# Reordering the start of a decoder-block kernel: w_in behind the modulation's row blocks, the first mixer ahead of scale2, the second mixer in FFN steps 0 to 7

## The edit

It changes orders and waits; all the transfers and all the products stay. In the start, w_in is issued once six w_ada blocks have been multiplied, and the gate's blocks once the first half of w_in has landed; TensorE takes the gate's four products together, behind the first mixer's stage 6. VectorE does the first mixer's stages 10 and 11 ahead of scale2's eight passes, which used to stand in front of them. Each pass writes its sum over the row it has just read instead of over row 0, so a row's place is free once the next pass has read it: the first and third chunk of w_fc1 wait for passes (5 and 13) and no longer for a reduction. The second tile's mixer has its stage 1 and 3 done ahead of the FFN, and its other stages in steps 0, 1, 2, 4, 6, 7, 13, 14, 15 of tile 0, as against 4, 5, 6, 8, 10, 11, 13, 14, 15. All later tiles keep their steps.

```diff
+STEADY = {3: 3, 4: 4, 5: 5, 6: 6, 8: 8, 10: 10, 11: 11, 13: 13, 14: 14, 15: 15}
+FIRST = {0: 4, 1: 5, 2: 6, 4: 8, 6: 10, 7: 11, 13: 13, 14: 14, 15: 15}
+
+def stage(i, jp):
+    return (FIRST if i == 0 else STEADY).get(jp, 0)
...
 def sp_late(e, v, j):
...
-            elif slot < 8:
-                e.wait_ge(S["d_unit"], 8 + 2 * slot + 2)
+            elif slot == 2:
+                e.wait_ge(S["d_unit"], 15)
+            elif slot == 3:
+                e.wait_ge(S["p_red"], 2)
...
 def sync_program(e):
...
+            e.wait_ge(S["l_win0"], 16)
             for n in range(8, NB):
                 sp_ada(e, n)
...
         def pool_fc1(e, c):
 
-            e.wait_ge(S["p_red"], 1 if c < 2 else c)
+            if c % 2 == 0:
+                e.wait_ge(S["d_unit"], 5 if c == 0 else 13)
+            else:
+                e.wait_ge(S["p_red"], c)
...
 def gpsimd_program(e):
...
+            e.wait_ge(S["p_ada"], 6)
             for hh in range(2):
                 e.dma_start(out=w_in_sb[:, hh * 4:(hh + 1) * 4, 0:1024],
                             in_=win_v[:, hh * 4:(hh + 1) * 4, :]).then_inc(S["l_win%d" % hh], 16)
-            e.wait_ge(S["p_ada"], 7)
             e.dma_start(out=w_out_sb[:], ...)
...
                     if i + 1 < NT:
-                        pool_mix(e, i + 1, jp)
+                        pool_mix(e, i + 1, stage(i, jp))
...
 def pe_late(e, v):
 
             e.wait_ge(S["d_unit"], 8 * v + 8)
-            acc = unit(v, 0 if v < 2 else 7)
+            acc = unit(v, 7)
...
-                e.wait_ge(S["a_t2"], 1)
-                e.wait_ge(S["d_t2"], 1)
+                e.wait_ge(S["a_vg"], 4)
...
 def tensor_program(e):
...
             pe_mix(e, 0, 4)
-            e.wait_ge(S["d_scb"], 8)
-            pe_ada(e, 8)
             e.wait_ge(S["d_fold"], 32)
             e.wait_ge(S["l_win0"], 16)
             e.wait_ge(S["l_win1"], 16)
             pe_mix(e, 0, 5)
             pe_mix(e, 0, 6)
-            for n in range(9, 11):
+            e.wait_ge(S["d_scb"], 8)
+            for n in range(8, 11):
                 pe_ada(e, n)
...
-                        pe_mix(e, i + 1, jp)
+                        pe_mix(e, i + 1, stage(i, jp))
...
 def scalar_program(e):
...
-            for m in range(1, 16):
...
-                act_mix(e, 0, m)
+            act_mix(e, 0, 1)
+            act_mix(e, 0, 3)
...
+            act_mix(e, 0, 11)
+            act_mix(e, 1, 1)
+            act_mix(e, 0, 13)
+            act_mix(e, 0, 14)
+            e.wait_ge(S["d_mc"], 4)
+            act_mix(e, 0, 15)
+            act_mix(e, 1, 3)
...
 def dve_late(e, v, ks):
...
-                e.scalar_tensor_tensor(out=unit(v, 0 if v < 2 else k), in0=unit(v, k), scalar=scv[:, k:k + 1],
-                                       in1=unit(v, 0 if v < 2 else k - 1), op0=ALU.mult, op1=ALU.add).then_inc(S["d_unit"], 1)
+                e.scalar_tensor_tensor(out=unit(v, k), in0=unit(v, k), scalar=scv[:, k:k + 1],
+                                       in1=unit(v, k - 1), op0=ALU.mult, op1=ALU.add).then_inc(S["d_unit"], 1)
...
 def vector_program(e):
...
             dve_ada(e, 11)
-            dve_late(e, 0, range(8))
             e.wait_ge(S["d_gp"], 4)
             dve_mix(e, step, 0, 10)
             dve_mix(e, step, 0, 11)
-            dve_late(e, 1, range(4))
+            dve_late(e, 0, range(8))
+            dve_mix(e, step, 1, 1)
             dve_mix(e, step, 0, 13)
             dve_mix(e, step, 0, 14)
-            dve_late(e, 1, range(4, 8))
+            dve_late(e, 1, range(8))
             dve_modulation(e, 1)
             e.wait_ge(S["d_mc"], 4)
             dve_mix(e, step, 0, 15)
+            dve_mix(e, step, 1, 3)
...
```

More of the change, by code:

```diff
@@ L674, in act_mix @@
                     elif i + 1 < NT:
-                        e.wait_ge(S["a_sq1"], 2 * i + (4 if i > 0 else 2))
+                        e.wait_ge(S["a_sq1"], 2 * i + 4)
                     e.activation(out=junk[:, 0:2, :].rearrange("p a c -> p (a c)"), in_=xs(slot, s), func=AF.Square,
@@ L687, in scalar_program @@
             e.wait_ge(S["g_init"], 2)
-            for m in range(1, 16):
[L689 to L694, removed]
-                act_mix(e, 0, m)
+            act_mix(e, 0, 1)
+            act_mix(e, 0, 3)
+            e.wait_ge(S["d_wm"], 1)
+            e.activation(out=wsp_sb[:].rearrange("p h t -> p (h t)"), in_=vg[:, 0, :],
+                         func=AF.Identity).then_inc(S["a_wsp"], 1)
+            e.wait_ge(S["d_mc"], 2)
+            act_mix(e, 0, 4)
+            act_mix(e, 0, 5)
+            act_mix(e, 0, 6)
+            act_mix(e, 0, 10)
+            act_mix(e, 0, 11)
[5 more added lines that the diff above has]
+            act_mix(e, 1, 3)
             for i in range(NT):
@@ L702, in scalar_program @@
                     e.activation(out=rl[:, jp % 2, :], in_=ps[:, FB[jp % 2], :], func=AF.Relu).then_inc(S["a_relu"], 1)
-                    if i + 1 < NT and (jp > 1 or i == 0):
-                        act_mix(e, i + 1, jp)
+                    if i + 1 < NT:
+                        act_mix(e, i + 1, stage(i, jp))
                     if jp == 12 and i + 2 < NT:
@@ L997, in vector_program @@
                 for jp in range(16):
-                    if i + 1 < NT and (jp > 1 or i == 0):
-                        dve_mix(e, step, i + 1, jp)
+                    if i + 1 < NT:
+                        dve_mix(e, step, i + 1, stage(i, jp))
                     if i == 0 and jp == 1:
```

## The computation

```python
mod = silu(c) @ w_ada + b_ada          # w_ada 1024 x 6144; c is one vector per sequence
shift1, scale1, gate1, shift2, scale2, gate2 = split(mod, 6)

h = rms_norm(x, norm1_pre) * (1 + scale1) + shift1
z = h @ w_in                           # 1024 x 1536
y_a = spatial_gating(z[..., :1024])    # gelu, layer norm, 128 x 128 causal mix per chunk and head
y_b = multiscale_pool(z[..., 1024:])   # trailing means of 2, 4, 8, 16 tokens, per-group projection
mix = concat([y_a, y_b]) @ w_out       # 1024 x 1024
x = x + gate1 * rms_norm(mix, norm1_post)

h = rms_norm(x, norm2_pre) * (1 + scale2) + shift2
f = square(relu(h @ w_fc1)) @ w_fc2    # 1024 x 4096, 4096 x 1024
x = x + gate2 * rms_norm(f, norm2_post)
```

## Where the time went without the edit

| what | value |
|---|---|
| time, median of 3 runs | 1370.82 us (1369.88 to 1371.85) |
| profiled execution: time; span of its slowest core | 1373.77 us; 1371.9 us |
| spans of the 8 cores | 1361.6 to 1371.9 us |
| TensorE busy | 1285.6 us, 94% |
| VectorE, ScalarE, GpSimd busy | 713.0, 514.2, 358.1 us |
| product with w_in for one tile (L409, L419, L425) | 64 matmuls of 277 ns or less, 16 of 386 ns |
| product with w_out for one tile (L445) | 32 matmuls of 390 ns |
| one FFN step (L587, L465) | 16 matmuls of 275 ns and 8 of 383 ns, overlapped |

### Its profile

The page is one execution under the profiler, slowest core; times in us unless marked ns, Lnnn a source line. Parts: engine busy times, 40 slices in busy tenths (PEclk is TensorE's granted clock), DMA queues, the critical chain, the costliest instruction groups (busy, mean ns, idle before and its releaser), DMA issues.

```text
span 1371.9 us, 26775 instructions; the slowest of 8 cores (1361.6 to 1371.9 us)
## 1 busy us (share of the span) xinstructions
PE 1285.6 (94%) x8734; PEld 858.4 (63%) x8878; DVE 713.0 (52%) x1910; ACT 514.2 (37%) x1123; POOL 358.1 (26%) x360
## 2 busy tenths in 40 slices
PE   4793589999999999999999999999999999999996
PEld 1361355766667676767666676767676666767674
DVE  1257434556465565646464655556464647465421
ACT  0121222525353443434353535334343525353321
POOL 1000223434333233222222221232222322222231
PEclk9885678999999999999999999999999999999998
DMA  9998997999778575535354354435353543534352
GB/s 221 298 287 206 214 167 118 171 168 166 172 154 193 158 188 154 158 121 170 123 145 148 124 156 136 149 116 174 107 165 123 157 136 125 168 124 124 124 172 105
DMA packets 89755, 219.03 MB, mean 160 GB/s; under 512 B 5906, under 2 KB 6162, under 8 KB 85780
## 3 DMA queue, kind: packets, MB, share of 16 engines
q1 hardware_dynamic: 72180, 174.16, 39.6%
q0 software_dynamic: 17440, 43.16, 20.7%
HBM read 235.29 MB, written 25.17 MB: 190 GB/s over the span
## 4 chain that ended last, share of the span: by engine, by line
PE 89%; DMA 6%; DVE 2%; issue 2%; SPq 0%; DVEq 0%; ACT 0%; POOL 0%; ACTq 0%; POOLq 0%
PE ps L587 32%; PE ps L465 31%; PE ps L445 8%; PE ps L419 4%; PE ps L425 4%; PE ps L409 4%; DMA fc2buf<-w_fc 4%; DMA fc_sb<-wada 3%; PE ps L394 2%; PE ps L487 1%; PE ps L481 1%; DVE fc_sb L902 1%; PE ps L433 1%; PE ps L510 0%; PE ps L498 0%
## 5 line engine op out<-in xcount | busy, mean ns | idle before, releaser
L587 PE MATMUL ps<-hP,fc_sb 128*128 128x256 bf16 x4096 | 489.4, 275 | 4.2 <-ACT hP L612 4.2
L465 PE MATMUL ps<-fc2buf,hid 128*128 128x512 bf16 x1936 | 470.8, 383 | 21.1 <-DMA fc2buf<-w_fc 15.2
L368 POOL TENSOR_TENSOR hid<-rl 128x512 bf16<-128x512 f32 x256 | 273.7, 1069 | 780.2 <-ACT rl L702 774.7
L587 PEld LDWEIGHTS ps<-hP,fc_sb 128*128 128x128 bf16 x4096 | 402.2, 99 | 91.4 <-issue 6.6
L465 PEld LDWEIGHTS ps<-fc2buf,hid 128*128 128x128 bf16 x2048 | 200.7, 98 | 209.6 <-issue 26.5
L702 ACT ACTIVATE rl<-ps 128x512 f32<-128x512 f32 x256 | 153.3, 599 | 370.1 <-PE ps L587 368.7
L445 PE MATMUL ps<-w_out_sb,yT 128*128 128x512 bf16 x496 | 119.3, 390 | 8.4 <-DVE tmp L854 7.4
L612 ACT ACTIVATE hP<-ps,mc 128x128 bf16<-128x128 bf16 x256 | 92.9, 467 | 60.2 <-PE ps L394 50.7
L445 PEld LDWEIGHTS ps<-w_out_sb,yT 128*128 128x128 bf16 x512 | 51.0, 100 | 71.9 <-issue 18.0
L667 ACT ACTIVATE junk<-ps 128x512 bf16<-128x512 f32 x64 | 38.2, 597 | 147.3 <-PE ps L445 147.3
L751 DVE TENSOR_SCALAR hP<-ps,mc 128x128 bf16<-128x128 bf16 x256 | 67.5, 336 | 43.1 <-PE ps L394 42.0
(11 more groups left out here) (94 smaller groups left out, 1003.0 us busy)
## 6 DMA issues: line engine op xcount, KB each, us to landing
fc2buf<-fc2s SPq DMA_DIRECT2D x200, 512.0 KB, 3.8
fc2buf<-w_fc POOLq DMA_DIRECT2D x56, 512.0 KB, 8.7
xb<-x SPq DMA_DIRECT2D x16, 1024.0 KB, 7.6
out<-xb SPq DMA_DIRECT2D x32, 512.0 KB, 6.0
fc_sb<-wada SPq DMA_DIRECT2D x12, 1024.0 KB, 36.9
fc_sb<-wadb SPq DMA_DIRECT2D x10, 1024.0 KB, 26.0
fc_sb<-w_fc POOLq DMA_DIRECT2D x4, 2048.0 KB, 31.1
fc2s<-fc2buf SPq DMA_DIRECT2D x16, 512.0 KB, 6.9
```

Source lines behind the costliest of these rows:

```text
L368: e.tensor_tensor(out=hid[:, jp % 3, :], in0=rl[:, jp % 2, :], in1=rl[:, jp % 2, :], op=ALU.mult).then_inc(S["g_hid"], 1)
L465: ins = e.matmul(ps[:, 2 * s + hf, :], lhsT=hid[:, jp % 3, jj * T + s * 128:jj * T + (s + 1) * 128], rhs=fc2buf[:, sl, jj, hf * 512:(hf + ...
L587: ins = e.matmul(ps[:, FB[jp % 2], jj * T:(jj + 1) * T], lhsT=fc1_sb[:, fc1_home(jp // 4), k, (j % 8) * 128:(j % 8 + 1) * 128], rhs=h2T[:, ...
```

## Expected

The prediction took transfers to bound the first 250 us, with TensorE nearly always busy afterwards. Some 4 us from earlier transfers plus some 6 us of filled waits gave 1370.8 - 10 = 1361 us, range 1351 to 1370.

## Timing with the edit

About level: a run takes 0.26% less time than it did.

The changed kernel takes 1367.33 us (median of 14 runs, 1366.1 to 1368.93) against 1370.86 us of the kernel before: ratio 0.9974, interval 0.9965 to 0.9983. Compared once more later, it took 1366.95 us against 1374.64 us, ratio 0.9947, interval 0.9933 to 0.9960: there the kernel before was slower and the changed one the same. The gain is 3.5 us by the first comparison and 7 to 8 us by the second; 10 us had been forecast, at 1361 us. Times are medians over all executions, while ratios, intervals and every figure by core leave out the executions in which the four cores of one die were several per cent slower throughout (at most two of a kernel's in each comparison, but three of the five with the loads put back). The profiled execution of the changed kernel took 1367.18 us.

A forecast was written before the change was run, and what follows sets the result against it.

The forecast's parts named there:

- some 6 us from filled waits: Second mixer's TensorE work, some 21 us, in steps 0 to 7: part falls into waits for w_fc2's slabs, gaining some 6 us.
- the transfers set the pace of the first 250 us: First 250 us: transfers set the pace, DMA share 0.83 at 100 to 120 us and 0.96 to 1.06 at 140 to 200.
- some 4 us from earlier transfers: Start: first w_fc1 chunk, released by five passes, fills part of 3.4 us free DMA at 100 to 120; gain some 4 us.
- the residual and the first FFN step should come some 8 us sooner: First mixer, no longer behind scale2's eight VectorE passes (some 10 us): its residual and first FFN step some 8 us sooner.
- The opposite side that was named: Start: w_in behind the row blocks delays first mixer, gate's blocks and all behind by some 5 us, 1376 us; slower: chance 0.10.

## Review

### Why the prediction was right in direction and too large

**Main cause.** At equal clock the gain comes from the second tile's mixer alone, and the rest of the change gives back about half of it. In the first tile TensorE runs into waits for w_fc2's slabs. Before, the second tile's two products with w_out, 2 x 3.45 us, stood behind the wait for the seventh slab and ahead of the second tile; now they are done before that slab lands, in time that TensorE would have waited. Against that, the reordered loads and VectorE passes make the slab land later: at 206.5 to 212.4 us over the cores of the changed kernel, for 202.8 and 203.0 us on the two cores of the kernel before that had the higher clock. Each part was run by itself. The table gives the median time of a core (in brackets the number of cores) over the executions, by the mean granted clock of its TensorE; no core of the first two rows lies between 0.965 and 0.969:

| kernel | core at 0.966 or more | core at 0.965 or less |
|---|---|---|
| before | 1365.3 us (204) | 1372.6 us (76) |
| before, with the second mixer moved alone | 1358.4 us (48) | 1365.5 us (16) |
| changed, with the second mixer put back | 1368.8 us (72) | none |
| changed | 1362.6 us (184) | none |

At equal clock the mixer is worth 6.9, 7.1 and 6.2 us in the three comparisons that the table allows, and the rest of the change costs 3.5 us without it and 4.2 us with it.

**Why the gain was 3.5 us once and over 7 us another time.** The rest of the change has a second effect: it kept TensorE's clock up. A core at the lower clock is some 7 us slower, and such cores were there in 27 of 35 executions of the kernel before, in the two comparisons in which it took 1375.4 and 1374.6 us, and in none of the changed kernel's 23. In the eight executions of the kernel before without such a core, all beside the changed kernel's second measurement, the median is 1370.0 us, 3 us above the 1366.95 us of the changed kernel beside them. In the first comparison the kernel before took 1370.86 us; its cores are on record for the profiled execution only, so that the 3.5 us there are the gain at equal clock is likely and not shown. The cost and the gain in clock hide each other in the times: the mixer moved alone took 1367.87 us and the whole change 1366.95 us, against 1374.64 us.

**Right: some 6 us from filled waits.** The prediction let part of the second mixer fall into the waits for slabs, for some 6 us. At equal clock the move measured 6.2 to 7.1 us. That the start of the second tile on the slowest core moved by 6 us as well, from 251.8 to 245.8 us, is luck: the first of the two cores had the lower clock, and the rest of the change held the second one back.

**Right: the transfers set the pace of the first 250 us.** 2 MB of copying that nothing waits for made the changed kernel 12.4 us slower. The Trainium skill, "DMA: Bandwidth & Descriptors", section "Specifications", puts the memory's limit for one core at about 358 GB/s. The trace agrees as far as it goes: with the engines at 0.99, 337 GB/s were moved from 100 to 120 us.

**Failed: "some 4 us from earlier transfers".** This is the term of the sum that had the wrong sign: the reordered start cost 3.5 to 4.2 us. The prediction let the first w_fc1 chunk, released by five passes for scale2 instead of a reduction on TensorE, go out sooner and fill free DMA time. But the passes themselves now stand behind the first mixer's stages 10 and 11, which wait for TensorE and ScalarE in turn: they begin at 112.2 to 115.4 us, for 94.6 and 95.7 us on the two cores with the higher clock before. So the first chunk goes out at 118.2 to 121.4 us, for 112.1 and 113.6 us, and the second some 8 us behind the first instead of with it. What filled the free time on the slowest core (DMA share 0.83 to 0.99 at 100 to 120 us) was not the chunk, which went out at 121.4 us there (120.7 us before), but blocks of w_ada that were issued later (those summed on VectorE from 61.7 us on instead of 51.6 us). In exchange the DMA engines stood empty at 47 to 50 us (share 0.01), where w_in waits for the sixth product and the gate's blocks wait for w_in.

The late release of w_in is part of the price and not all of it. With w_in issued after three products instead of six, the time was 1364.3 us and the median core 1360.3 us, 2.3 us sooner than in the changed kernel but still 2 us behind the mixer moved alone. With the loads put back altogether, and the new order of passes kept, the DMA engines ran low from 115 us (shares 0.73 and 0.23 in the next two 5 us on one core) until the first w_fc1 chunk went out at 122.6 us, and the median core took 1363.9 us (two executions): no gain, and 5.5 us behind the mixer moved alone. So the cost comes with the new order of the passes, of the gate's products and of the releases that hang on them; these were not tried apart.

**Failed: "the residual and the first FFN step should come some 8 us sooner".** The residual did: VectorE begins its second half at 113.2 us on core 1 after, for 122.1 us on core 4 before. The first FFN step did not. Its first product started at 144.6 us on core 4 before, and at 148.2 us on core 1 after:

```profile
144.60 5.63 PE L587 MATMUL ps<-hP,fc_sb 128*128 128x256 bf16 x32 [4.19 <-ACT hP L612]
```

```profile
148.24 2.08 PE L600 MATMUL ps<-hP,fc_sb 128*128 128x256 bf16 x9 [4.18 <-ACT hP L625]
```

At the higher clock the loss is greater: 136.4 and 137.8 us on cores 2 and 3 before, 145.1 to 148.2 us after. The first FFN step needs the first mixer's residual and all sixteen passes for scale2 and shift2, so the 10 us of passes taken from in front of the residual stand behind it instead, and the second tile's first norm was put between them besides. With the mixer moved alone, which has that norm too, the first product started at 140.3 to 141.6 us on the cores with the higher clock.

**The opposite side that was named** (w_in late, everything behind it pushed back by 5 us, 1376 us) did happen in kind: with w_in released three products sooner, and the gap that it leaves closed, the time was some 3 us lower. It was paid out of the gain.

**What was not seen: the kernel before was not the same on all its cores.** In its profile six cores had the lower clock, 0.81 from 75 to 100 us and 0.78 to 0.81 from 200 to 230 us, and second tiles at 246.7 to 251.8 us; the two others had 1.0 and 0.94 to 1.0, and 242.6 and 241.0 us, within the 239.9 to 245.8 us of the changed kernel. The rows that the prediction rests on came from the slowest core, and its idle and free times were read as those of every core. A forecast made on core 3 would have found no free DMA time at 100 to 120 us (shares 0.99 and 1.04), and no room for a chunk released sooner.

### What to carry to other kernels

Where transfers bound a stretch, count the bytes ahead of the transfer that is waited for last: in this kernel no new order among them paid at equal clock, empty moments cost time, and moving work of the engines paid where that work had stood behind that transfer. Before a release is put on another instruction, look at when that instruction will run in the new order: five passes are fewer than eight and a reduction, but they came later. Before a sum is made from the slowest core, look at the best one too, and compare cores at the same clock: two effects of one change can hide each other in the time of the slowest core.

### What the runs showed of the hardware that was not expected

**A clock between the levels.** Between about 75 and 230 us TensorE's granted clock does not rise above 0.81 on six cores of the kernel before and on two of the run with the mixer alone (0.81 from 75 to 100 us; less where TensorE waits); it lies between the two levels of 1.2 and 2.4 GHz, and 32 products with w_in take 4.20 us there for 3.49 us. Ahead of it TensorE had worked without a pause from about 45 us on, but so had the cores that kept 1.0. No core shows it in the six profiles of kernels with the new order of passes and gate products, in all of which TensorE pauses between 60 and 75 us (busy 2.5 to 12.2 us of the 15). By the mean clock (0.965 or less) such cores were there in 27 of 35 executions of the kernel before and in 7 of 8 with the mixer alone, and always as neighbours: 0 with 1, 2 with 3, 4 with 5, 6 with 7. What it hangs on was not tried. The Trainium skill, "TensorE: Matmul & The Clock Gate", section "Seeing it yourself", describes a peak-current limiter that takes a whole die to 13/16 (0.8125). The number agrees; the rest does not fit these traces: cores 2 and 3 of a die had 0.81 while 0 and 1 of the same die had 1.0, and from 240 us on all eight work densely at 1.0.

**A copy within memory at half the rate.** 2 MB read and written within memory held up the slabs by some 12 us, where loads of the same size at 335 GB/s would take 6.3 us. 2.1 MB in 12.4 us are 169 GB/s; if reading and writing both count, 4.2 MB are 338 GB/s, the rate of the loads. The mixed stretches, 161 to 168 GB/s at a share of 1.0, are no second witness: most of what they move are slabs that the list of transfers counts with 512 KB each, their bfloat16 size, while 1 MB of float32 is read. Whether reading and writing both count, or the share of the queues sets it, stays open.
